# Output products in tile order, with a fourth weight place and a normalisation per tile

### What is the reference?

```python
def mixing_sublayer(h, ...):
    ...
    gates = jax.nn.sigmoid(z[..., COL_C_END:].reshape(bsz, seq, N_BRANCHES, d))
    merged = gates[:, :, 0] * y_a + gates[:, :, 1] * y_b + gates[:, :, 2] * y_c
    return layer_norm(ALPHA * h + merged @ w_o, ln_g, ln_b)

def peer_sublayer(h, w_pq, ...):
    q = (xt @ w_pq).reshape(n_tok, PEER_HEADS, 2, PEER_HALF)
    ...                       # top-k of product keys, experts, gates
    act = gelu(einsum('tkd,td->tk', u_tab[ec], xc))
    y = einsum('tk,tkd->td', gc * act, v_tab[ec])
    return layer_norm(ALPHA * h + y, ln_g, ln_b)
```

### What does the change do?

The twelve output products of group 1 are ordered by tile and then by chunk. The chunk that group 1 uses last (`("o", 3, 1)`) gets a place of its own, 8 KB per partition at offset 88 KB of the arena, held before by work that ended with the attention; the other late chunks keep going round through three places, and the turn skips it. `first_norm` takes one tile, and is called for each of the three as soon as its fourth chunk has been added, after the pair that goes with that product.

```diff
+FOURTH = RING + EXTRA
 def out_units(g):
-    return [(("WO", g, c, r), "dve") for c in range(4) for r in range(len(GROUPS[g]))]
+    return [(("WO", g, c, r), "dve") for r in range(len(GROUPS[g])) for c in range(4)]
...
     held = {RING + j: ("S0", PAIRS - 1) for j in range(EXTRA)}
+    held[FOURTH] = ("O", PAIRS - 1)
+    turn = 1
...
+        elif key == ("o", 3, 1):
+            slot = FOURTH
         else:
-            slot = (i - late - 1) % LATE_RING
+            slot, turn = turn % LATE_RING, turn + 1
...
         def ring_place(slot):
+            if slot == FOURTH:
+                return at(88, 8).rearrange("p (k n) -> p k n", k=DK)
             return (slot01, slot23, slot45)[slot // 2][:, slot % 2]
...
-            def first_norm(g):
+            def first_norm(g, r):
                 c.wait()
-                inverse_deviations(list(GROUPS[g]), OUT_CHUNKS)
+                inverse_deviations([GROUPS[g][r]], OUT_CHUNKS, r)
                 dve.wait_ge(gain_in, 64)
-                for r in GROUPS[g]:
-                    normalised(h_tile(r), r, slice(0, D), h1_ready)
+                normalised(h_tile(GROUPS[g][r]), GROUPS[g][r], slice(0, D), h1_ready)
...
-            first_norm(0)
+            first_norm(0, 0)
...
                 tail_unit(key)
                 pairs(tail_pairs(n - 1) if n else 0, tail_pairs(n))
-            first_norm(1)
+                if key[0] == "WO" and key[2] == 3:
+                    first_norm(1, key[3])
```

More of the change, by code:

```diff
@@ L487, in build @@
         beta_out, beta_copied, bias_in = sem("beta_out"), sem("beta_copied"), sem("bias_in")
-        ring_in = [sem(f"ring_in{j}") for j in range(RING + EXTRA)]
+        ring_in = [sem(f"ring_in{j}") for j in range(RING + EXTRA + 1)]
         full = sem("psum_full")
```

### Where does the old version spend its time?

The page is one execution under the profiler, slowest core; times in us unless marked ns, Lnnn a source line. Parts: engine busy times, 40 slices in busy tenths (PEclk is TensorE's granted clock), DMA queues, the critical chain, the costliest instruction groups (busy, mean ns, idle before and its releaser), DMA issues.

```text
span 1665.8 us, 19379 instructions
## 1 busy us (share of the span) xinstructions
PE 1604.2 (96%) x7048; PEld 1187.4 (71%) x7048; DVE 1180.4 (71%) x2540; ACT 329.4 (20%) x702; POOL 639.0 (38%) x536
## 2 busy tenths in 40 slices
PE   8999999999999997999999898999999999999996
PEld 7788877987555584788887775666666666656784
DVE  4443148315778987999996888887756865577897
ACT  2301014211111202211121565100100010012442
POOL 2000000000565663536546222663755564454440
PEclk9999999999999998999999999999999999999998
DMA  8613400494999997989999867999999999999994
GB/s 303 208 57 109 138 32 1 169 336 151 337 387 398 350 404 262 330 338 389 386 345 409 279 191 234 374 409 410 409 410 410 410 409 410 410 408 409 341 360 140
DMA packets 153673, 510.56 MB, mean 307 GB/s; under 512 B 14519, under 2 KB 41144, under 8 KB 144964
## 3 DMA queue, kind: packets, MB, share of 16 engines
q0 software_dynamic: 74672, 271.55, 42.3%
q1 hardware_dynamic: 78908, 237.79, 38.5%
HBM read 497.71 MB, written 16.29 MB: 309 GB/s over the span
## 4 chain that ended last, share of the span: by engine, by line
PE 87%; DVE 6%; DMA 5%; issue 1%; ACT 1%; ACTq 0%
PE ps L776 86%; DMA arena<-in_u_cols_dram 3%; DVE arena L1665 1%; PE ps L788 1%; DVE arena L1749 1%; DVE arena L1683 1%; DMA arena<-in_v_tab_dram 1%; DVE arena L1672 1%; DVE hotg L1672 1%; DMA arena<-in_w_o_dram 1%; DVE arena L1357 0%; DVE arena L1354 0%; ACT arena L1090 0%; DMA arena<-in_mem_dram 0%; DVE rs L1346 0%
## 5 line engine op out<-in xcount | busy, mean ns | idle before, releaser
L776 PE MATMUL ps<-arena 128*128 128x256 f32 (+6 forms) x5384 | 1295.3, 401 | 28.2 <-DMA arena<-in_u_cols_dram 6.3
L776 PEld LDWEIGHTS ps<-arena 128*128 128x128 f32 (+2 forms) x5384 | 925.3, 187 | 378.9 <-issue 181.7
L735 POOL DMA_INDIRECT arena<-in_u_tab_dram,experts x256 | 315.3, 1232 | 628.0 <-DVE dots L1683 335.6
L747 POOL DMA_INDIRECT arena<-in_v_tab_dram,experts x256 | 313.2, 1223 | 180.0 <-DVE arena L1709 124.2
L1709 DVE SCALAR_TENSOR_TENSOR arena<-arena,coef 128x1024 f32<-128x1024 f32 x242 | 312.1, 1290 | 68.5 <-DMA arena<-in_v_tab_dram,experts 68.1
L1683 DVE CUSTOM_DVE_ANT_0 arena<-arena 128x1024 f32<-128x1024 f32 x256 | 312.4, 1224 | 62.7 <-DMA arena<-in_u_tab_dram,experts 62.5
L1090 ACT ACTIVATE arena<-ps 128x256 f32<-128x256 f32 (+2 forms) x204 | 85.3, 421 | 677.1 <-PE ps L776 651.2
L1090 ACT ACTIVATE arena<-ps,bT 128x128 f32<-128x128 f32 (+2 forms) x68 | 36.6, 538 | 294.7 <-PE ps L776 294.7
L1757 DVE TENSOR_TENSOR v_low<-arena,v_high 128x1024 fp32r<-128x1024 f32 x45 | 55.1, 1223 | 32.5 <-ACT a_high L1252 32.4
L776 PE MATMUL ps<-v_low,a_high 128*128 128x512 f32 x180 | 75.4, 419 | 0.7 <-DVE a_low L1759 0.7
L1251 ACT ACTIVATE v_high<-arena 128x1024 fp32r<-128x1024 f32 x45 | 47.7, 1060 | 120.9 <-DMA arena<-in_v_tab_dram 114.1
(11 more groups left out here) (148 smaller groups left out, 1019.0 us busy)
## 6 DMA issues: line engine op xcount, KB each, us to landing
arena<-in_u_cols_dram SPq DMA_DIRECT2D x128, 512.0 KB, 6.8
arena<-in_v_tab_dram SPq DMA_DIRECT2D x128, 512.0 KB, 6.8
arena<-in_w_in_dram SPq DMA_DIRECT2D x37, 1024.0 KB, 5.7
arena<-in_w_pq_dram SPq DMA_DIRECT2D x8, 1024.0 KB, 7.3
arena<-in_w_o_dram SPq DMA_DIRECT2D x8, 1024.0 KB, 9.5
gates_kept<-arena SPq DMA_DIRECT2D x16, 512.0 KB, 3.6
arena<-gates_kept SPq DMA_DIRECT2D x8, 1024.0 KB, 10.3
beta_copies<-beta_rows SPq DMA_DIRECT2D x1, 4608.0 KB
```

Of the source, the lines that this page charges most:

```text
L735: nc.gpsimd.indirect_dma_start(out=u_ring[:, n % ROWS, :], out_offset=None, in_=u_tab[0], in_offset=bass.IndirectOffsetOnAxis(ap=experts[: ...
L747: nc.gpsimd.indirect_dma_start(out=v_ring[:, n % ROWS, :], out_offset=None, in_=v_tab[0], in_offset=bass.IndirectOffsetOnAxis(ap=experts[: ...
L776: return nc.tensor.matmul(dst, lhsT, rhs, start=start, stop=stop, skip_group_check=True)
```

### What were the times without the change?

| | before |
|---|---|
| median of three runs | 1669.53 us |
| the profiled execution | 1667.56 us |
| its span in the trace | 1665.8 us |
| TensorE matmul (PE) busy | 1604.2 us, 96% |
| VectorE (DVE) busy | 1180.4 us, 71% |
| ScalarE (ACT) busy | 329.4 us, 20% |
| DMA, mean over the span | 307 GB/s |

### What happened to the run time?

Run time stayed within half a per cent, up by 0.23%.

The changed kernel takes 1672.1 us, the median of 21 runs (1668.52 to 1675.74), against 1667.14 us for the kernel before, 21 runs too. The ratio is 1.0023 with a 95% interval of 1.0017 to 1.0029: slower by 3.8 us (2.8 to 4.8). The ratio agrees with the means of the runs, 1671.89 and 1668.01 us, which are 3.87 us apart; the two medians are 4.96 us apart.

The account below looks back on a forecast made before the run. TensorE was taken to set the pace at 3.47 us per output product, with DMA full and VectorE nearly so. Last normalisation 1.0 us earlier against a 1.3 us weight stall gave +0.3 us: 1669.5 us, 8 in 10 between 1664.0 and 1674.0.

Parts of the forecast that it names:

- the sum of its terms: Output products and normalisations: last normalisation 1.0 us earlier against a weight stall of about 1.3 us, together +0.3 us.
- All four weight chunks are needed within 10.4 us of the first product; TensorE waits about 1.3 us for them.: Among the twelve output products: third chunk asked for at 582.6, needed at 590.8, median load 9.5 us; stall about 1.3 us.
- VectorE has no room beside the pairs, so the last normalisation ends only 1.0 us earlier.: On VectorE among the products: 0.24 us wait per product against 4.65 us per normalisation; last ends at 636.6, 1.0 us earlier.
- TensorE idles for the third tile instead of the first, and later stages only shift with it.: After the output products: TensorE's idle time moves to the third tile; later stages only shift, with no further cost given.

### Why was the prediction wrong?

The forecast was no change, 1669.5 us, with the sum of its terms "near zero"; measured were 1672.1 us, inside the stated range of 1664 to 1674, but 3.8 us (2.8 to 4.8) slower than before. That the number came within 2.6 us is in part luck. It started from the median of three runs of the kernel before, 1669.53 us; 21 runs have 1667.14 us, and the forecast sum of +0.3 us from there would have missed by 4.7 us.

The main cause of the slowdown is TensorE's clock at the queries. In the changed kernel TensorE idles 9.19 us before the third tile, the granted clock falls to half, and it is still at half for the first 5 us of the queries: their first 32 matmuls in the trace take 13.03 us instead of 10.56. With ten extra products of TensorE in that idle time, and nothing else altered, the clock stayed at 1.0, these matmuls took 10.56 us and the kernel 1666.69 us, a ratio to before of 0.9989 (0.9978 to 0.9999). A wait for late weights, 1.64 us, is the smaller cost beside it. Step by step:

- *All four weight chunks are needed within 10.4 us of the first product; TensorE waits about 1.3 us for them.* Held: the twelve products took 1.64 us longer. The wait was expected for the third chunk alone; the fourth came a little late too. The chain of waits shows the fourth chunk's load and the product that waited for it:

```profile
584.66 12.82 DMA arena<-in_w_o_dram
597.52 3.73 PE ps L783 x16
```

  With a place of its own for the third chunk as well, the products took 41.84 us instead of 43.33 and the kernel 1670.08 us.
- *VectorE has no room beside the pairs, so the last normalisation ends only 1.0 us earlier.* Held: the third tile's transposes start 54.26 us after the first product, 53.69 before; less the 1.64 us of waiting for weights that is 1.07 us earlier. In the run in which a place for the third chunk removed that wait, they started 0.91 us earlier than before. With the ten pairs moved behind the last normalisation, they started after 49.01 us.
- *TensorE idles for the third tile instead of the first, and later stages only shift with it.* This is the step that failed. The idle time did move to the third tile, and the shift at its transposes, 0.57 us, is close to the forecast sum of 0.3. But the stages behind it did not only shift: at half clock the last transposes took 0.23 us more and the queries 2.47, a cost that the forecast put at nothing, though the profile before has granted clocks of 0.50 and 0.64 between 632 and 640 us. In that profile the transposes of three tiles, some 2 us each with short waits, stand between the long wait and the queries, and the clock came back during them, at about 639, so its low spell cost the queries nothing. In the changed kernel only one tile's transposes, 1.97 us, stand there. With the wait for weights the terms are -1.07 + 1.64 + 0.23 + 2.47 = 3.27 us, the whole distance from the first product to the dense products in the two traces, against 3.8 us measured. The two spans differ by 3.7 us; what remains, a start 1.67 us later and an end stage 1.24 us shorter, also differs among the other profiles by such amounts.

The Trainium skill's page "TensorE: Matmul & The Clock Gate", section "HAM oscillation — how this bites in real kernels", describes this pattern for a wait on DMA: the wait drops the clock, and the next matmuls start slow. This case's trace agrees, for a wait on VectorE: 0.50 in the window of 636 to 640 us, where TensorE is almost idle, and 13.03 us for work that takes 10.56.

That the wait is longer and nearer to the queries is not the whole of it, and may not be what decides. With tile order kept and the three normalisations put back behind the last product, TensorE idled 6.97 us and then 0.55 between transposes, exactly as before; still the clock returned only at about 647.4, the queries took 12.73 us, and the kernel 1671.63. The clock was at half for about 10 us in the profile of before, 14 in that of the changed kernel and 17 in that with the normalisations put back. The mean granted clock over all runs goes the same way: 0.9918 for 29 runs of before, 0.9908 for the 21 of the changed kernel, 0.9904 for the 12 with the normalisations put back, and 0.9947 for the 12 of the changed kernel with extra products. Single runs of before spread from 0.989 to 0.994, so one profile is one draw. The runs show what the low clock at the queries costs; what sets the moment of its return, and so why it came earlier in the kernel before, stays open.

What the edit could have gained was lost in three ways. Most of it never came, because VectorE's pairs filled the room: with the pairs moved behind the last normalisation the queries started 5.25 us earlier than in the changed kernel, counted from the first product, though the whole then took 1689.36 us. Of the 1.07 us that did come, the weights took back 1.64 us and the clock 2.7 us more. With both of the last two mended, by the extra products and the third chunk's place, the kernel is faster than before: 1665.63 us, ratio 0.9983 (0.9972 to 0.9994). In the trace this is 1.48 us: 0.89 for the third tile's earlier transposes and 0.59 for the transposes at full clock. No run held the kernel before at full clock from the output products through the queries, so what the new order alone is worth rests on the trace.

### What carries over to other kernels?

When a change moves an idle time of TensorE, look at what follows it: a wait can cost its length and, beyond it, the half clock at the start of the heavy matmuls. Cheap work between the two is no safeguard: with the same waits and the transposes of three tiles ahead of them, the first queries took 10.56 us in the profile of before and 12.73 with tile order and the normalisations put back. Filling the one long wait that was left ahead of the queries with extra products did help, in both runs that did so. Read the granted clock of the stretch in the profile before, not only the busy share. And an operation moved in among others gains only the idle time of its own engine there: 0.24 us per product here, against 4.8 us to be placed.

### What was not expected of the hardware?

A filled wait can still leave a low spell behind it. Ten extra products in the changed kernel, which ended 0.6 us before the awaited tile, kept the clock at 1.0 throughout. Seven in the kernel before, which ended 0.96 us before the first awaited tile, kept it at 1.0 through the wait. But then came the transposes of three tiles, 1.09 us each with waits of 1.42 us between them, and the clock fell at about 641.3 us, when the queries had just begun and TensorE was at work: 12.25 us instead of 10.56, and 1670.4 us for the kernel, a ratio of 1.0014 (1.0003 to 1.0026). Whether filling the short waits too would have held the clock was not tried.
